# An encoder step on one Trainium2 core: down products in a block by high parts, the sample tile later, part of the norm's scaling on ScalarE

**Trace summary.** One profiled execution on the slowest core, in us unless ns is written; L12 is line 12 of the kernel. 1 busy time (PEld: TensorE's weight loads), 2 busy tenths in 40 slices (PEclk: granted clock), 3 DMA queues, 4 the chain that ended last, 5 costly groups with the idle time before them and its releaser, 6 DMA issues.

```text
span 1472.9 us, 27721 instructions
## 1 busy us (share of the span) xinstructions
PE 1412.4 (96%) x9390; PEld 1233.5 (84%) x9390; DVE 1053.2 (72%) x2069; ACT 683.6 (46%) x1605; POOL 243.0 (16%) x401
## 2 busy tenths in 40 slices
PE   7999999999999979999999999999899999999996
PEld 6988887787878867777889999999799999999994
DVE  6336654665624255458899889999898888888886
ACT  5133445555546576533544444444454444444442
POOL 3024644543422112222000000000000000000011
PEclk9999999999999999999899999999999999999998
DMA  6321102100021024021223322332222222222212
GB/s 179 113 80 40 30 19 73 42 17 16 15 72 37 15 66 151 1 73 46 97 88 103 97 85 85 107 120 86 86 87 86 85 86 93 100 91 85 85 72 93
DMA packets 93657, 110.62 MB, mean 75 GB/s; under 512 B 6023, under 2 KB 83368, under 8 KB 93564
## 3 DMA queue, kind: packets, MB, share of 16 engines
q1 hardware_dynamic: 92540, 109.60, 23.0%
q10 hardware_dynamic: 1040, 0.00, 0.0%
HBM read 98.66 MB, written 10.77 MB: 74 GB/s over the span
## 4 chain that ended last, share of the span: by engine, by line
PE 76%; DVE 14%; issue 4%; ACT 3%; POOL 1%; DMA 1%; DVEq 0%; SPq 0%; POOLq 0%; ACTq 0%
PE acc L911 20%; PE acc L912 19%; PE acc L913 19%; PE acc L1083 6%; PE acc L1107 3%; DVE w_lo L1874 3%; PE acc L1145 3%; PE acc L1129 2%; DVE dn_lo L1991 2%; DVE part L1987 1%; DVE h_lo L1946 1%; PE acc L926 1%; PE acc L1260 1%; DVE low_z L1778 1%; DVE part L1977 1%
## 5 line engine op out<-in xcount | busy, mean ns | idle before, releaser
L911 PE MATMUL acc<-ohi,w_hi 128*128 128x256 f32 (+1 forms) x1056 | 305.2, 289 | 1.1 <-DVE part L1977 1.1
L913 PE MATMUL acc<-ohi,w_lo 128*128 128x256 f32 (+1 forms) x1056 | 305.1, 289 | 0.0
L912 PE MATMUL acc<-olo,w_hi 128*128 128x288 f32 (+1 forms) x880 | 255.1, 290 | 0.0
L911 PEld LDWEIGHTS acc<-ohi,w_hi 128*128 128x128 f32 x1056 | 200.6, 190 | 7.3 <-DVE part L1977 1.3
L913 PEld LDWEIGHTS acc<-ohi,w_lo 128*128 128x128 f32 x1056 | 200.6, 190 | 0.0
L1940 DVE TENSOR_TENSOR x<-acc,x 128x512 f32<-128x512 f32 x198 | 135.0, 686 | 50.4 <-PE acc L913 48.8
L912 PEld LDWEIGHTS acc<-olo,w_hi 128*128 128x128 f32 x880 | 166.4, 189 | 4.9
L1507 ACT CAST w_hi<-w_sum 128x512 fp32r<-128x512 f32 x129 | 80.2, 621 | 182.2 <-DVE w_sum L652 96.1
L911 PE MATMUL acc<-dn_hi,h_hi 128*128 128x512 f32 x352 | 145.2, 413 | 14.7 <-issue 8.7
L2125 POOL TENSOR_SCALAR meansq<-sumsq 128x1 f32<-128x1 f32 (+1 forms) x27 | 11.3, 418 | 812.2 <-ACT sq_junk L1318 756.2
L912 PE MATMUL acc<-dn_lo,h_hi 128*128 128x512 f32 x352 | 140.1, 398 | 0.0
(11 more groups left out here) (255 smaller groups left out, 3321.8 us busy)
## 6 DMA issues: line engine op xcount, KB each, us to landing
w_raw<-in_w_gate_dram SPq DMA_DIRECT2D x22, 1024.0 KB, 7.5
w_raw<-in_w_up_dram SPq DMA_DIRECT2D x22, 1024.0 KB, 5.3
down_raw<-in_w_down_dram SPq DMA_DIRECT2D x44, 512.0 KB, 4.1
win_raw<-in_w_in_dram SPq DMA_DIRECT2D x22, 512.0 KB, 3.8
x_in<-in_x_prompt_dram SPq DMA_DIRECT2D x8, 512.0 KB, 7.2
wo_raw<-in_w_out_dram SPq DMA_DIRECT2D x8, 512.0 KB, 4.0
x<-in_x_prompt_dram SPq DMA_DIRECT2D x8, 512.0 KB, 4.6
out_dram<-x SPq DMA_DIRECT2D x8, 512.0 KB, 2.6
```

Of the source, the lines that this page charges most:

```text
L911: pe.matmul(out, a_hi, b_hi, start=first, stop=False)
L912: pe.matmul(out, a_hi, b_lo, start=False, stop=False)
L913: return pe.matmul(out, a_lo, b_hi, start=False, stop=last)
```

**Starting point.**

| | value |
|---|---|
| time, median of 3 | 1474.38 us |
| the profiled execution | 1474.68 us, span 1472.9 us, mean granted clock 0.986 |
| TensorE matmuls busy | 1412.4 us, 96% of the span, 9390 instructions |
| VectorE busy | 1053.2 us, 72% |
| ScalarE busy | 683.6 us, 46% |
| GpSimd busy | 243.0 us, 16% |
| chain of work that ended last | TensorE 76%, VectorE 14%, issue 4%, ScalarE 3% |
| matmuls issued every 0.23 us (128x512) at granted clock 1.00 | 0.43 us apart just after the stands at 1047.9 and 1447.4 us |

**Reference program.**

```python
def trunk(x, q_pos, caches, p):
    ...
        mix, st = token_mix(rms_norm(x, p['norm_attn_g'][l]), q_pos, layer_cache, l, p)
        x = x + mix
        xn = rms_norm(x, p['norm_ffn_g'][l])
        gate = jnp.einsum('btd,df->btf', xn, p['w_gate'][l])
        up = jnp.einsum('btd,df->btf', xn, p['w_up'][l])
        x = x + jnp.einsum('btf,fd->btd', jax.nn.silu(gate) * up, p['w_down'][l])
    ...
    return rms_norm(x, p['final_norm_g']), stacked
```

**Patch.** TensorE: the transposes of tile 8 come after the seven gate products of the first group, where they came after two. After the last group of each pass the first two down products (one row tile, two halves of columns) are run as a block, `down_block`: first high by high for both, then high by low one hidden row tile after the other, then low by high, each with its own wait. ScalarE takes over from VectorE the row scaling of tiles 7 and 8 (`scale_tile`) and the gain scaling of tiles 6, 7 and 8 (`gain_rows`, 128 or 64 columns an instruction). In the last group of a pass the high and low parts of the down weights and of the first two quarters of the hidden rows are made earlier, and the low parts of the next weights later. At the change of pass the sums and parts of the next pass's operand are put in another order. At the end tile 4 is normed before tile 8, and the last tile is scaled and stored in two halves.

```diff
@@ -36,7 +36,7 @@
...
 DOWNS = (8, 10)
-FINAL_ORDER = (0, 1, 2, 3, 6, 7, 8, 4, 5)
+FINAL_ORDER = (0, 1, 2, 3, 6, 7, 4, 8, 5)
...
@@ -896,12 +896,17 @@
...
                 to = ypr[j] if j < NT - 1 else y_sample.rearrange("a p d -> (a p) d")
+                if place == NT - 1:
+                    sp.dma_start(to[:, 0:512], x1[:, j, 0:512]).then_inc(y_stored, 16)
+                    sp.wait_ge(y_ready, NT + 1)
+                    sp.dma_start(to[:, 512:1024], x1[:, j, 512:1024]).then_inc(y_stored, 16)
+                    continue
                 sp.dma_start(to, x1[0:rows_of(j), j]).then_inc(y_stored, 16)
...
                 sp.wait_ge(vrow_out[m], 16 * len(v_stores[m]))
-            sp.wait_ge(y_stored, 16 * NT)
+            sp.wait_ge(y_stored, 16 * (NT + 1))
...
@@ -1268,6 +1273,29 @@
...
+            def down_block(p):
+                quarters, splits = quarters_to(p, NG, 0), 2 * NG * (p + 1)
+                rows = slice(256, 256 + P)
+                halves = (slice(0, 512), slice(512, 1024))
+                pe.wait_ge(dn_hi_ready, splits)
+                pe.wait_ge(h_hi_ready, quarters - 2)
+                for m, cols in enumerate(halves):
+                    pe.wait_ge(y_added, downs_to(p, NG - 1, m - 1))
+                    for k in range(2):
+                        pe.matmul(bank(6 + m), h_hi[:, k, rows], dn_hi[:, k, cols], start=k == 0, stop=False)
+                for k in range(2):
+                    pe.wait_ge(dn_split, splits - 1 + k)
+                    for m, cols in enumerate(halves):
+                        pe.matmul(bank(6 + m), h_hi[:, k, rows], dn_lo[:, k, cols], start=False, stop=False)
+                pe.wait_ge(h_ready, quarters - 2)
+                for m, cols in enumerate(halves):
+                    for k in range(2):
+                        mm = pe.matmul(bank(6 + m), h_lo[:, k, rows], dn_hi[:, k, cols], start=False, stop=k == 1)
+                    mm.then_inc(down_ready, 1)
+                for m in range(2, DOWNS[p]):
+                    down(p, m, downs_to(p, NG - 1, m - 1), quarters, splits)
             def group(p, i):
...
@@ -1278,8 +1306,8 @@
...
                     product(0, 0, s, k, True)
-                    if s == 0 and k == 1:
-                        turn2(NT - 1)
+                if s == 0:
+                    turn2(NT - 1)
             pe.wait_ge(xg2_ready, 2 * NT)
...
@@ -1288,8 +1316,7 @@
...
                 group(0, i)
-            for m in range(DOWNS[0]):
-                down(0, m, downs_to(0, NG - 1, m - 1), quarters_to(0, NG, 0), 2 * NG)
+            down_block(0)
             for s in range(2):
...
@@ -1297,8 +1324,7 @@
...
                 group(1, i)
-            for m in range(DOWNS[1]):
-                down(1, m, downs_to(1, NG - 1, m - 1), quarters_to(1, NG, 0), 4 * NG)
+            down_block(1)
...
@@ -1519,6 +1545,26 @@
...
+            def scale_tile(j):
+                n = rows_of(j)
+                act.wait_ge(rstd2_ready, j + 1)
+                act.activation(xs2[j % 2][0:n], x1[0:n, j], ACT.Identity, scale=rstd[0:n, NT + j:NT + j + 1])\
+                    .then_inc(xs2_ready, 1)
+            def gain_rows(j):
+                for t in (2 * j, 2 * j + 1):
+                    act.wait_ge(xt2_ready, t + 1)
+                    for q in range(4):
+                        d = 4 * (t % 2) + q
+                        if j < NT - 1:
+                            src, to = bank(4 + t % 4, P, at=q * P), raw_below[:, d, 128 * j + 32:128 * j + 32 + P]
+                        else:
+                            src = bank(4 + t % 4, DEC, at=q * P).rearrange("p (r n) -> p r n", n=32)
+                            to = raw_below[:, d, 512:1088].rearrange("p (r n) -> p r n", n=288)[:, :, 256:288]
+                        ins = act.activation(to, src, ACT.Identity, scale=gain_ffn[:, d:d + 1])
+                    ins.then_inc(xg2_ready, 1)
             for j in range(NT):
...
@@ -1537,10 +1583,13 @@
...
                 if j == 7:
+                    gain_rows(6)
                     act.wait_ge(x_sum, 3)
                     high_x(0, 3)
-            act.wait_ge(x_sum, 4)
-            high_x(0, 6)
+                    scale_tile(7)
+                    act.wait_ge(x_sum, 4)
+                    high_x(0, 6)
+                    gain_rows(7)
...
@@ -1552,7 +1601,14 @@
...
-            def group(p, i, first, last):
+            def high_down(p, i, first):
+                act.wait_ge(down_loaded, i * 32 + (352 * p + 32))
+                if not first:
+                    act.wait_ge(down_ready, downs_to(p, i, 0))
+                for t in range(2):
+                    act.copy(dn_hi[:, t], down_raw[:, t]).then_inc(dn_hi_ready, 1)
+            def group(p, i, first, last, block=False):
                 n = PASS_COLS[p]
...
@@ -1562,6 +1618,11 @@
...
                             act.copy(parts[s][q][:, 0:n], bank(product_bank(s, k, first), n)).then_inc(part_copied, 1)
+                        if s == 1 and k == 4 and not block:
+                            high_down(p, i, first)
+                        if block and s == 1 and k == 5:
+                            high_h(p, i, 0, first)
+                            high_h(p, i, 1, first)
                         if not (last and s == 1):
...
@@ -1574,12 +1635,12 @@
...
                             act.activation(part, part, ACT.Silu).then_inc(silu_done, 1)
-                        if s == 1 and k == 4:
-                            act.wait_ge(down_loaded, i * 32 + (352 * p + 32))
-                            if not first:
-                                act.wait_ge(down_ready, downs_to(p, i, 0))
-                            for t in range(2):
-                                act.copy(dn_hi[:, t], down_raw[:, t]).then_inc(dn_hi_ready, 1)
+                        if block and s == 1 and k == 3:
+                            high_down(p, i, first)
+                        if first and s == 0 and k == 2:
+                            scale_tile(NT - 1)
+                        if first and s == 0 and k == 6:
+                            gain_rows(NT - 1)
                         if last and s == 0 and 1 <= k <= 4:
...
@@ -1587,17 +1648,18 @@
...
                             square(k - 1, x1[:, k - 1], sq_junk, 2 * NT + k - 1, sq3_done)
-                for q in range(4):
+                if block and not last:
+                    high_x(1, 0)
+                for q in range(2 * block, 4):
                     high_h(p, i, q, first)
...
             group(0, 0, True, False)
-            with act.Fori(1, NG) as i:
+            with act.Fori(1, NG - 1) as i:
                 group(0, i, False, False)
+            group(0, NG - 1, False, False, True)
+            high_x(1, 1)
             act.wait_ge(x_sum, 6)
             high_x(1, 2)
-            act.wait_ge(product_ready, products_to(0, NG - 1, 1, 3))
-            for k in (0, 1):
-                high_x(1, k)
             act.wait_ge(x_sum, 7)
...
@@ -1607,13 +1669,18 @@
...
                 group(1, i, False, False)
-            group(1, NG - 1, False, True)
-            for place, j in enumerate(PASS_TILES[1]):
-                act.wait_ge(y_added, downs_to(1, NG - 1, 2 * place + 2))
+            group(1, NG - 1, False, True, True)
+            for place, j in enumerate(FINAL_ORDER):
+                if place < 4:
+                    continue
+                if j == 4:
+                    act.wait_ge(y_added, downs_to(1, NG - 1, 6))
+                    act.copy(tail_low[0:DEC], x1[DEC:P, NT - 1]).then_inc(tail_copied, 1)
                 if j == NT - 1:
-                    act.copy(tail_low[0:DEC], x1[DEC:P, j]).then_inc(tail_copied, 1)
                     act.wait_ge(tail_joined, 1)
-                act.wait_ge(sq3_done, place + 4)
+                else:
+                    act.wait_ge(y_added, downs_to(1, NG - 1, 2 * PASS_TILES[1].index(j) + 2))
+                act.wait_ge(sq3_done, place)
                 square(j, x1[:, j], sq_junk, 2 * NT + j, sq3_done)
...
@@ -1638,20 +1705,12 @@
...
                 j, half = t // 2, t % 2
-                n = rows_of(j)
                 dve.wait_ge(xt2_ready, t + 1)
...
                 g = gain_ffn[:, 4 * half:4 * half + 4].rearrange("p (q o) -> p q o", o=1)
-                if j < NT - 1:
-                    at = (0, 128, 256, 384, 512, 640, 800, 928)[j]
-                    dve.tensor_tensor(raw_below[:, 4 * half:4 * half + 4, at:at + P], src[:],
-                                      g.to_broadcast([P, 4, P]), ALU.mult).then_inc(xg2_ready, 1)
-                    return
-                for right in range(2):
-                    at = 768 + 288 * right
-                    ins = dve.tensor_tensor(raw_below[:, 4 * half:4 * half + 4, at:at + 32],
-                                            src[:, :, 32 * right:32 * right + 32], g.to_broadcast([P, 4, 32]), ALU.mult)
-                ins.then_inc(xg2_ready, 1)
+                at = (0, 128, 256, 384, 512, 640)[j]
```

(82 more changed lines are left out.)

**Predicted.** TensorE was taken to bound most of the span, with VectorE's list deciding at the three places where TensorE stands. Gains of 5.5, 3 and 4.5 us sum to 13 us: 1474.4 becomes about 1461 us, range 1455 to 1468.

**After the run.** The edit saved 0.82% of the run time.

The median of 5 runs fell from 1474.38 to 1463.01 us; the ratio is 0.9918, with a 95% interval of 0.9896 to 0.9941, so some 9 to 15 us were won. The profiled execution took 1460.40 us, with a span of 1458.6 us and a mean granted clock of 0.994.

A forecast was written before the change was run, and what follows sets the result against it.

The forecast's parts named there:

- The start of the first pass: First feed-forward pass, first group: TensorE's wait for tile 8 goes and VectorE loses nearly 5 us of work; 5.5 us won.
- The wait and the clock: Start of the first pass: TensorE's 5.96 us wait for tile 8's rows goes; the granted clock was 0.78 over 20 us.
- The deduction: First group of the first pass: it then leans on VectorE, and ScalarE delays tile 7 by about a microsecond.
- the worry: First group of the first pass: after the transposes move, it leans on VectorE; no separate size given.
- ScalarE, waiting in order: Start of the first pass: ScalarE now waits in order for transposes and delays tile 7 by about a microsecond.
- The change of pass: Between the passes: little more than VectorE's 2.73 us wait for ScalarE's high parts is won, as VectorE loses no work; 3 us.
- The end: Kernel end, TensorE's stand of 4.31 us: 2 us of stand, 1.5 us of clock, about 1 us from the last scaling; 4.5 us.
- the halves of the last tile: Kernel end: halving the last scaling of 1.28 us, with half the store behind it, gives about 1 us.
- The block of high parts first: At the change of pass, the block of down products can start once the high parts are there; no size of its own.
- the sum of 13 us: Whole kernel: gains at the first pass's start, the change of pass and the end, taking 1474.4 to about 1461 us.

**Why the prediction was right, and which terms were off.**

The main cause of the gain: TensorE no longer stands 5.96 us at the start of the first feed-forward pass for a tile that the pass doesn't read, and no longer runs the products behind that stand at half clock. That stretch is 8.1 us shorter by the traces, of the 11.8 us that the whole stretch from the first transposes on won (11.4 us by the medians). Two parts of the change are needed for it. With the transposes moved alone, and all the scaling left on VectorE, only 3.6 us were left at the third group, since VectorE was busy 12.79 of 13 us and made TensorE stand 2.61 us (this kernel took 0.9966 of the time before); with the scaling on ScalarE alone, and the transposes early, 2.75 us were won (0.9954); with both 8.1 (0.9918).

1461 us was forecast, with 1455 to 1468 as the range; 1463.0 us was measured. The reasons, one by one:

- The start of the first pass was put at 5.5 us: the wait of 5.96 us and its slow clock go, but the first group then leans on VectorE. It measured 8.1 us. The wait and the clock were right: beside the 5.96 us, 24 matmuls behind the stand had taken 5.27 us, where 24 take 2.88 us otherwise, so an estimate of the clock's part is 2.4 us. The deduction was not: TensorE ran through the first group with no wait for VectorE, at a clock of 1.00. The experiment that left the work on VectorE shows that the worry was sound, and that ScalarE's share of the scaling is what removed it.
- ScalarE, waiting in order, was to delay tile 7 by about a microsecond. The first product came 0.59 us later, for a wait of 0.36 us on ScalarE's rows of tile 7. The Trainium skill's page "ScalarE: Activation LUTs", section "What ACT_TABLE_LOAD costs", gives an activation 186 ns, 93 ns for each scale or bias read from a tile, and 0.833 ns an element; an estimate by it is 1.13 us for a row tile of 1024 columns, and the trace has 1.19 us for it. VectorE took 0.75 us for the same rows in the kernel before. ScalarE was the slower engine for the work, and it paid, since it had the time.
- Not in the forecast at all: 2.1 us were given back in the ordinary groups of the first pass, 0.23 us in each. The diff puts ScalarE's high part of the down weights ahead of the high part of weight slot 4 in every group, not only in a pass's last. VectorE's low part of slot 4 waits for it, the low part of the down weights comes later, and TensorE waits for that at its first down product. With that one order put back the period of a group fell from 32.13 to 31.89 us, that of the kernel before, and the stretch from the first transposes on from 813.1 to 811.2 us. The kernel took 1461.1 us, which alone is within the spread of the runs.
- The change of pass was put at 3 us: TensorE's stand of 4.34 us was to shrink by little more than VectorE's own wait of 2.73 us, since VectorE loses no work there. It measured 2.1 us. VectorE's wait is gone (it is busy for 15.93 us of the 16 from 1033 to 1049 us) and its list was the limit, as forecast, but the stand did not shrink: the first block ran early, but VectorE's sum of its first product, which the third product's bank waits for, came at 1042.73 us, behind low parts and another sum, when the product had been done since about 1039 us. TensorE stood 4.27 us there, beside 1.23 us ahead of the block, and the slow clock came after that. What was won came later: stands of 1.46 and 0.30 us are gone, and the slow stretch is 8 matmuls and not 12.
- The end was put at 4.5 us: 2 us of the 4.31 us stand, 1.5 us of clock, 1 us by the halves of the last tile. It measured 3.9 us: 1.16 us of the stand (4.31 against 1.95 and 1.20), some 2.3 us of clock (the rest of the 3.4 us won up to TensorE's last matmul), and 0.4 us behind it. The halves of the last tile are in these 0.4 us together with the new order of the tiles; no run takes the two apart.
- The block of high parts first, which the change is built around at two places, was credited with the earlier start there. With the block undone and the earlier parts kept (one run), the change of pass took 19.89 us against 20.22, and the end 27.75 against 27.74: the block gives nothing that shows, and the gains come from the parts made earlier and from VectorE's new order. Which of those two, at the change of pass, was not tried.

So the sum of 13 us came near the measured 11.8 us of the traces in part by luck: 2.6 us too little at the start stood against 2.1 us of give-back, which a line of the diff showed and the forecast passed over, and 1.5 us too much at the other two places.

The clock, as rows show it: before, it was at 0.50 from 704.5 to 708.5 us, behind the stand of 5.96 us (the first number behind the last bracket in the line below), and matmuls of 128x512 came every 0.43 us behind those of 4.34 and 4.31 us where they come every 0.23 us otherwise.

```profile
704.50:708.50 4.00, 4.00 (x20) 4.00 (x20) 2.35 (x5) 0.62 (x1) 0.00 (x0) 0.50 0.00 0
```

The Trainium skill's page "TensorE: Matmul & The Clock Gate", section "What's actually happening", has two levels, 1.2 GHz for an idle and 2.4 GHz for a busy array; the trace agrees, with 0.50 and 1.00.

**What to carry to other kernels.**

When an in-order engine stands for an operand, look first whether anything that follows soon reads it; if not, move the wait behind the work that is ready, and then see whether the engine that feeds the next stage has room, since the wait can come back there: here 3.5 of 7.1 us were lost again by the third group. Moving work to a slower engine that is idle can be worth more than its duration says. Where a helper is lifted out of a loop to serve a special case, check that the ordinary iterations keep their order: a swap of two instructions cost 0.23 us a group here.

**What the runs showed of the hardware.**

A stand's length alone did not tell whether the clock fell. Behind a stand of 2.61 us (after the first group's products in the kernel with only the transposes moved) matmuls of 128x256 came every 0.21 us where they otherwise come every 0.12 us; behind one of 3.21 us (the end of the kernel without the block) those of 128x512 kept coming every 0.23 us, and the granted clock from 1437.9 to 1443 us is 1.00. What TensorE did before was alike in both, products back to back. That last kernel has both cases: behind its stand of 2.59 us, at the change of pass, matmuls of 128x512 came every 0.43 us.

The stretch before the first transposes, which is the same in all kernels here, took between 645.5 and 651.8 us in six profiled executions, with granted clocks of 0.97 to 0.99 from 450 us on and of 0.98 to 1.00 from 150 to 300 us. That spread is as large as the effects of most parts of this change, so these were read from stages of the trace and not from whole times.
